# A hybrid decoder step: VectorE takes the remainders of all expert weight units, GpSimd of none

### What does this kernel compute?

```python
h = jax.nn.silu(jnp.einsum('nd,edf->nef', xt, wg)) * jnp.einsum('nd,edf->nef', xt, wu)
y = jnp.einsum('nef,efd->nd', h * combine[:, :, None].astype(h.dtype), wd)
```

### Which lines change?

The string becomes 24 times V. Every use of it follows: `lows` on VectorE now issues all 24 subtractions of a pair, the loop on GpSimd finds no G and issues none, and SyncE and TensorE wait on `v_split` for every unit. The second edit leaves out the first count of `g_split`, which would be a count of zero. The semaphore, the loops, the slots and the order of everything else stay.

```diff
-PAIR_LOWS = "VVVG" * 6
+PAIR_LOWS = "V" * 24
...
             dve.sem_inc(s["v_split"], PAIR_LOWS.count("V"))
-            dve.sem_inc(s["g_split"], PAIR_LOWS.count("G"))
+            if "G" in PAIR_LOWS:
+                dve.sem_inc(s["g_split"], PAIR_LOWS.count("G"))
```

### What does the profiler show before the change?

How to read it: one execution, slowest core, us unless ns; L and a number is a source line. 1 busy time by engine, 2 the same in 40 slices (tenths; PEclk the granted TensorE clock), 3 DMA queues, 4 the chain that set the end, 5 groups by cost and what they waited for, 6 DMA issues and landing times.

```text
span 1776.0 us, 24083 instructions
## 1 busy us (share of the span) xinstructions
PE 1355.2 (76%) x8114; PEld 1173.9 (66%) x8115; DVE 1077.3 (61%) x1149; ACT 735.2 (41%) x787; POOL 618.9 (35%) x303
## 2 busy tenths in 40 slices
PE   4877989878349998999059589898862789999960
PEld 4877878777237777777059588787761577777750
DVE  2378261632538888887553953434444588888857
ACT  1142211110248777776213312112112577778842
POOL 4440153411134343433255313352212243334342
PEclk7995889879669999999569868797886799999985
DMA  6640132222069999997425311232123699999942
GB/s 183 214 143 13 48 109 62 84 67 103 27 254 344 359 357 359 360 374 252 113 83 179 108 46 40 73 97 71 63 84 120 251 350 360 357 351 367 348 154 111
DMA packets 179896, 330.30 MB, mean 186 GB/s; under 512 B 44632, under 2 KB 115968, under 8 KB 179680
## 3 DMA queue, kind: packets, MB, share of 16 engines
q1 hardware_dynamic: 134960, 256.76, 42.0%
q10 hardware_dynamic: 39984, 55.36, 8.9%
q0 software_dynamic: 4864, 17.04, 2.5%
HBM read 278.45 MB, written 50.70 MB: 185 GB/s over the span
## 4 chain that ended last, share of the span: by engine, by line
PE 41%; DVE 22%; issue 14%; ACT 10%; DVEq 4%; DMA 4%; ACTq 3%; SPq 1%; POOL 1%; POOLq 0%
PE ps L571 11%; PE ps L879 9%; PE ps L774 6%; DVE ws L1841 4%; ACT ws L1212 3%; DVE ws_more L1841 2%; DVE x L1708 2%; PE ps L579 2%; PE ps L628 1%; PE ps L720 1%; DVE x L1706 1%; DVE act_h L1858 1%; PE ps L856 1%; ACT ws_more L1212 1%; ACT yb L1244 1%
## 5 line engine op out<-in xcount | busy, mean ns | idle before, releaser
L856 PE MATMUL ps<-ws,XeT 128*128 128x512 f32 x1152 | 281.9, 399 | 10.6 <-DVE ws L1841 9.1
L571 PE MATMUL ps<-xsT,ws 128*128 128x260 f32 x2112 | 272.2, 293 | 12.4 <-ACTq L963 6.6
L571 PEld LDWEIGHTS ps<-xsT,ws 128*128 128x128 f32 x2112 | 269.5, 199 | 14.5 <-issue 13.0
L856 PEld LDWEIGHTS ps<-ws,XeT 128*128 128x128 f32 x1152 | 216.0, 191 | 62.1 <-DVE ws L1841 14.3
L468 POOL TENSOR_SCALAR ws<-raw 128x1024 fp32r<-128x1024 f32 x72 | 92.7, 1288 | 340.8 <-PE ps L571 179.1
L1841 DVE TENSOR_TENSOR ws<-raw,ws 128x1024 fp32r<-128x1024 f32 x96 | 168.7, 1773 | 38.0 <-ACT ws L1212 37.9
L470 POOL TENSOR_TENSOR ws<-raw,ws 128x1024 fp32r<-128x1024 f32 x72 | 184.9, 2568 | 10.6 <-issue 0.6
L512 POOL TENSOR_TENSOR ws<-raw_a,ws 128x1024 fp32r<-128x1024 f32 x32 | 87.2, 2726 | 184.8 <-ACT ws L1212 184.8
L1212 ACT ACTIVATE ws<-raw 128x1024 fp32r<-128x1024 f32 x128 | 129.0, 1054 | 35.6 <-PE ps L879 32.0
L1841 DVE TENSOR_TENSOR ws<-raw_a,ws 128x1024 fp32r<-128x1024 f32 x64 | 127.2, 2007 | 14.7 <-ACT ws L1212 14.7
L512 POOL TENSOR_TENSOR ws<-raw,ws 128x1024 fp32r<-128x1024 f32 x32 | 81.6, 2549 | 136.7 <-ACT ws L1212 136.6
(11 more groups left out here) (348 smaller groups left out, 2101.2 us busy)
## 6 DMA issues: line engine op xcount, KB each, us to landing
raw<-in_exp_w_up SPq DMA_DIRECT2D x96, 512.0 KB, 6.0
raw<-in_exp_w_gate SPq DMA_DIRECT2D x64, 512.0 KB, 6.2
raw<-in_w_in SPq DMA_DIRECT2D x56, 512.0 KB, 4.0
raw_b<-in_exp_w_gate SPq DMA_DIRECT2D x48, 512.0 KB, 6.0
raw_a<-in_exp_w_down SPq DMA_DIRECT2D x48, 512.0 KB, 4.4
raw_b<-in_exp_w_down SPq DMA_DIRECT2D x48, 512.0 KB, 7.7
xd<-blank SPq DMA_DIRECT2D x32, 512.0 KB, 5.0
raw_a<-in_exp_w_up SPq DMA_DIRECT2D x32, 512.0 KB, 6.0
```

Of the source, the lines that this page charges most:

```text
L571: op = nc.tensor.matmul(ps[:, b + 2 * c + th, 0:HALF], w[a][:, k, c * P:(c + 1) * P], xsT[:, bb, 4 * half + k, th * HALF:(th + 1) * HALF], ...
L856: op = nc.tensor.matmul(ps[:, 2 * e + m, :], XeT[:, bb, e, 2 * q + kk, :], w[a][:, kk, :], start=q + kk + i3 == 0, stop=q == 3 and kk == 1 ...
```

### What were the times without the change?

| | us |
|---|---|
| median of 3 executions | 1771.5 |
| lowest and highest | 1764.61, 1773.78 |
| the profiled execution's own time | 1777.75 |
| its span in the trace | 1776.0 |
| mean granted TensorE clock over the span | 0.84 |

### What did the forecast say?

Bound: each pair's chain through TensorE, ScalarE's H(9) and VectorE's run from L(9) to act_h. 34.4 us (run) plus 19.5 (clock) make 53.9, so 1771.5 - 53.9 = 1717.6 us; range 1704 to 1742.

### Did it help?

The edit saved 2.7% of the run time.

| | before | after |
|---|---|---|
| median, us (executions) | 1772.64 (4) | 1726.03 (4) |
| lowest and highest | 1764.61, 1776.05 | 1724.69, 1726.55 |
| the profiled execution's own time | 1777.75 | 1724.69 |
| its span | 1776.0 | 1722.9 |

The ratio of the times is 0.973, with a 95% interval of 0.9705 to 0.9754: 2.7% faster. In three later comparisons, on three chips, the kernel before stood at 1776.1, 1776.0 and 1774.6 us (13, 19 and 11 executions), so the gain is between 46.6 and some 50 us.

A forecast was written before the change was run, and what follows sets the result against it.

The forecast's parts named there:

- Steps 1 and 2: Pair loop: GpSimd's six remainders go to VectorE; second expert's act_h starts 2.15 us earlier, 34.4 us in all.
- Step 3: TensorE's wait for second expert's act_h: shrinks from 2.44 to about 1.0 us, still VectorE's, so the full 2.15 comes through.
- Step 4: TensorE's clock in the down matmuls after the act_h wait: all 14 falls go, 19.5 us.
- Rival A: TensorE's clock still falls even after a wait of 1.0 us: 1737 us; chance 0.20.
- Step 5: SyncE's weight loads: 387 GB/s needed, queue has kept 410 and 411, so no wait but little cover.
- Rivals B and C: Weight transfers become the bound (B, 1728 us, chance 0.08) or are it already (C, stays at 1771, chance 0.05).
- Step 6: Start of a layer: VectorE does six remainders instead of five, then waits 20.02 us for first rows; costs nothing.
- clock term: TensorE's clock falls in the expert pairs: 19.5 us taken as given back, bounds 0 and 19.5.

The follow-up runs named there:

- the side subtractions: Changed kernel with GpSimd subtracting two tiles of x into an unused region at its six old places, results unneeded; 1878.9 us, ratio 1.056.
- memsets: Changed kernel with GpSimd only writing 2560 columns of an unused region at its six old places; 1726.6 us, ratio 0.9707.
- act_h forward: Changed kernel with VectorE making act_h of the second expert ahead of remainders L(20) and L(21); 1710.4 us, ratio 0.9645.

### Why was the prediction right, point by point?

*The bound.* The chain that closes over ScalarE's H(9), VectorE's run to act_h and TensorE was read rightly: the time went with the run in the kernels built to test it (1725 us with GpSimd's work outside it, 1770 with it inside, 1780 with the old length restored).

*Steps 1 and 2, the run.* 16.0 us forecast, 15.96 measured, from 18.17. That the stretch is GpSimd's doing was inferred from two overlaps in a timeline; the side subtractions and memsets have now shown it, and narrowed it to GpSimd's reads.

*Step 3, what is late next.* Still act_h, as said. The wait is 1.35 us and not 1.0, because the transposes of the first expert's act_h no longer wait either, so TensorE arrives 0.3 us sooner. That changes no sum.

*Step 4, the clock.* All falls of the profile went, as forecast. Its size was nearly right for the profile it was counted in, and 2.4 and 3.6 us too large for the two others. The conclusion held: there was no fall behind a wait for act_h of up to 1.48 us. Part of its grounds did not. I judged 1.0 us harmless by two waits of 1.87 and 1.88 us in the mixer stage, but waits of 1.9 us in the expert stage were followed by a fall in 8 of 14 pairs. The margin was smaller than those rows made it look. Rival A is out.

*Step 5, the transfers.* 387 GB/s were forecast and 381 to 391 measured, and with act_h forward the windows read 397 to 408. Rivals B and C are out. The Trainium skill's figure of about 358 GB/s from HBM (DMA: Bandwidth & Descriptors, "Where 436 GB/s comes from") is no ceiling here: whole pairs run above it.

*Step 6, the start of a layer, was wrong.* I named the cover, VectorE's 20 us of idle time, and stopped there. VectorE was covered, but the sixth remainder lies beside GpSimd's indirect transfers, which are on the path to the first rows, and makes their issue longer: 24.6 us instead of 23.1 for 20 of them. TensorE waits 1.1 and 1.2 us more in the profile. Price: 2.3 us, of which the issue accounts for 1.5.

*The sum and the median.* Against the profile it was made in, the sum says 1723.8 and the profiled execution took 1724.69. That closeness is luck, for inside it two errors cancel.

The first is that the expert stages gained more than I said. From the first transposes of a layer's stage (L838) to the last of act_h there are now 292.6 and 294.3 us in place of 321.4 and 321.1, with 1.6 us more from the last 36 down matmuls in each layer: 58.7 us, where 53.9 were forecast. Of the surplus of 4.8, 1.9 us are the first gate matmuls of layer 0, which ran at the higher clock this time (5.76 us for 24 instead of 7.67; in other profiles of both kernels they do either). About 1.2 are the pairs themselves: those without a fall went from 39.83 to 37.60 us, 2.23 less and not 2.15. About 1.5 are what I left out of the falls: the four transposes ahead of the down matmuls were slow too in some pairs (1.13 us at 669.46 instead of 0.75).

The second is that the rest of the program gave 5.6 us back, 2.3 of them by step 6; most of the rest lies ahead of layer 0's expert stage, for which TensorE began to wait at 479.5, 483.3 and 479.8 us in the three profiles of before and at 482.3 and 482.7 in the two of after. That is the spread of one kernel, and no cause in the change is shown.

The step that put the forecast 8.4 us low was the last: I carried the gain over to a median of three executions, 1771.5, which lay low. With 11 to 19 executions it was 1775 to 1776, near the profiled 1777.75; 1776 - 53.9 = 1722 would have been the better forecast. The 4 us that this still lacks have the size of step 6 and of the clock term's excess.

### What carries over to other kernels?

When a helper engine takes a share of the work, compare what the main engine's own instructions cost with and without it beside them: here, with six of 24 subtractions taken off VectorE, the other 18 kept it busy 30.9 us a pair, and all 24 by themselves now 28.5 (their groups' busy times sum to 493.9 and 455.6 us in 16 pairs). Ask first which stretch of which engine the cycle runs through, since that is where an overlap has its price: with GpSimd off the three units inside the run the whole gain was there, and with it off the three outside only some 6 us. And when an instruction is added under the cover of idle time, look at what it does to its neighbours, not only at whether its own engine has time.

### What did the runs show of the hardware?

While GpSimd's subtraction reads SBUF, a VectorE subtraction with two inputs there all but stands: 2.23 us lost in 2.36 us of overlap. It can go the other way too. In the kernel with the side subtractions, one of GpSimd's took 6.57 us instead of 2.44 while VectorE's went on from 689.13 at their full pace:

```profile
689.13 3.48 DVE L1847 TENSOR_TENSOR ws<-raw_a,ws 128x1024 fp32r<-128x1024 f32 x3
...
689.42 6.57 POOL L517 TENSOR_TENSOR gap<-x 128x1024 f32<-128x1024 f32 x1 [8.17 <-ACT ws L1217]
...
692.53 1.21 DVE L1847 TENSOR_TENSOR ws<-raw_b,ws 128x1024 fp32r<-128x1024 f32 x1
```

There VectorE's instructions were under way first, and GpSimd's ended at 695.99, 2.25 us after the fourth of them. GpSimd's memsets and VectorE's subtractions don't disturb each other (2232 to 2257 ns for all 96 memsets, 1220 for the remainders). GpSimd's issue of indirect transfers does suffer from VectorE's two-input subtractions: 0.95 us rises to 1.63 and 1.97 beside them, as the timeline of the changed kernel shows:

```profile
489.64 0.95 POOL L502 DMA_INDIRECT xd<-x,di  x1 [0.30 <-issue]
...
490.48 4.63 DVE L1842 TENSOR_TENSOR ws<-raw,ws 128x1024 fp32r<-128x1024 f32 x4 [2.41 <-ACT ws L1212]
...
490.90 1.63 POOL L502 DMA_INDIRECT xd<-x,di  x1 [0.30 <-issue]
...
492.83 1.97 POOL L502 DMA_INDIRECT xd<-x,di  x1 [0.30 <-issue]
...
495.11 1.96 POOL L502 DMA_INDIRECT xd<-x,di  x1 [0.30 <-issue]
```

In the kernel before, two of them were as long (1.63 and 1.96 us); the third, which the sixth remainder now meets, was not:

```profile
492.32 1.21 POOL L502 DMA_INDIRECT xd<-x,di  x1 [0.31 <-issue]
```
